# GpSimd waits, at every eighth place from 400 on, for a U row that it issued two places before

## The diff under test

In GpSimd's loop, at s = 400, 408, ..., 520 (16 places), GpSimd first waits until the U rows of place s - 2 have landed, and only then issues the V rows of place s - 13 and the U rows of place s.

```diff
+PACED = 400
...
             for s in range(16 * NG + LAG):
+                if PACED <= s < 16 * NG and s % 8 == 0:
+
+                    pool.wait_ge(s_ld[(s - 2) % RING], 16 * ((s - 2) // RING + 1))
                 if s >= LAG:
                     v_rows_of((s - LAG) // 16, (s - LAG) % 16)
                 if s < 16 * NG:
                     u_rows_of(s // 16, s % 16)
```

## The computation

```python
def chunk(args):                       # xc: tokens, ic: 128 picked experts of each, gc: their gates
    xc, ic, gc = args
    u_sel = u[ic]
    v_sel = v[ic]
    act = jax.nn.gelu(jnp.einsum('cd,ced->ce', xc, u_sel), approximate=False) * gc
    return jnp.einsum('ce,ced->cd', act, v_sel)
```

## Baseline

| what | value |
|---|---|
| time, median of 3 | 1646.51 us |
| the profiled execution: time / span | 1648.82 / 1647.0 us |
| PE / DVE / ACT / POOL busy | 84% / 65% / 25% / 66% |
| DMA moved over the span | 628.90 MB, mean 382 GB/s |
| of it the queue of the gathers | 553.72 MB |
| DMA rate in 1350 to 1600 us | 409 GB/s in each 50 us |
| chain that ended last, by engine | DMA 37%, PE 31%, POOL 14% |

### One profiled run, no edit

How to read it: one execution, slowest core, us unless ns; L and a number is a source line. 1 busy time by engine, 2 the same in 40 slices (tenths; PEclk the granted TensorE clock), 3 DMA queues, 4 the chain that set the end, 5 groups by cost and what they waited for, 6 DMA issues and landing times.

```text
span 1647.0 us, 15189 instructions
## 1 busy us (share of the span) xinstructions
PE 1388.9 (84%) x4334; PEld 652.6 (40%) x4334; DVE 1069.7 (65%) x2780; ACT 411.4 (25%) x971; POOL 1093.5 (66%) x1079
## 2 busy tenths in 40 slices
PE   7989979999876799789888788887999777777777
PEld 3445533356422145333454234443466222222222
DVE  4579676674566675785645675587656666666643
ACT  2233232131221231332222222332312222222211
POOL 1028767677676776687766767677777767777773
PEclk9999989999999999999999999998999999999999
DMA  8169999999999999999999999999999999999998
GB/s 313 51 236 362 405 376 363 390 380 403 406 409 410 409 407 404 407 383 402 406 403 406 409 402 404 406 375 357 405 403 408 409 410 409 409 409 409 409 409 303
DMA packets 192130, 628.90 MB, mean 382 GB/s; under 512 B 19448, under 2 KB 23328, under 8 KB 192048
## 3 DMA queue, kind: packets, MB, share of 16 engines
q0 software_dynamic: 152064, 553.72, 85.5%
q1 hardware_dynamic: 39984, 74.22, 12.3%
HBM read 626.81 MB, written 1.05 MB: 381 GB/s over the span
## 4 chain that ended last, share of the span: by engine, by line
DMA 37%; PE 31%; POOL 14%; DVE 9%; issue 7%; ACT 2%; SPq 0%; POOLq 0%; ACTq 0%; DVEq 0%
DMA arena<-in_peer_v_dram,ids 28%; PE banks L1562 16%; POOL arena L515 14%; DMA arena<-in_peer_u_dram,ids 9%; PE banks L1261 4%; DVE arena L1184 3%; PE banks L1430 3%; PE banks L1398 2%; PE banks L1368 1%; PE banks L1209 1%; PE banks L1400 1%; PE banks L1342 0%; DVE ndex_scores_and_softplus L1034 0%; PE banks L1421 0%; PE banks L1444 0%
## 5 line engine op out<-in xcount | busy, mean ns | idle before, releaser
L1562 PE MATMUL banks<-arena,diagonals 128*128 128x512 f32 (+1 forms) x2096 | 1005.2, 612 | 209.8 <-DMA arena<-in_peer_v_dram,ids 173.6
L515 POOL DMA_INDIRECT arena<-in_peer_v_dram,ids x528 | 547.5, 1037 | 267.7 <-PE banks L1562 167.3
L515 POOL DMA_INDIRECT arena<-in_peer_u_dram,ids x528 | 541.5, 1026 | 273.4 <-issue 153.8
L1562 PEld LDWEIGHTS banks<-arena,diagonals 128*128 128x128 f32 (+1 forms) x2096 | 367.3, 190 | 766.1 <-issue 670.7
L1184 DVE SCALAR_TENSOR_TENSOR arena<-arena,banks 128x1024 f32<-128x1024 f32 x260 | 317.4, 1221 | 249.3 <-DMA arena<-in_peer_u_dram,ids 243.0
L1184 DVE SCALAR_TENSOR_TENSOR arena<-arena,x_rows 128x1024 f32<-128x1024 f32 x268 | 327.7, 1223 | 186.3 <-DMA arena<-in_peer_u_dram,ids 182.2
L788 ACT ACTIVATE diagonals<-ident,activations 128x128 f32<-128x128 f32 x512 | 156.4, 388 | 316.3 <-DVE activations L1161 307.4
L1430 PEld LDWEIGHTS banks<-x_norm_T,weight_blocks 128*128 128x128 f32 x960 | 118.3, 191 | 27.2 <-issue 26.2
L1430 PE MATMUL banks<-x_norm_T,weight_blocks 128*128 128x128 f32 (+1 forms) x960 | 119.9, 278 | 0.6 <-ACT heads_T L659 0.6
L770 ACT ACTIVATE gelu<-dots 128x8 f32<-128x8 f32 x66 | 13.7, 208 | 383.5 <-DVE arena L1184 383.3
L1398 PE MATMUL banks<-weight_blocks,heads_T 128*128 128x512 f32 x128 | 62.8, 607 | 0.1
(11 more groups left out here) (242 smaller groups left out, 904.2 us busy)
## 6 DMA issues: line engine op xcount, KB each, us to landing
weight_blocks<-in_peer_w_q_dram SPq DMA_DIRECT2D x64, 512.0 KB, 8.1
arena<-in_peer_u_dram,ids POOLq DMA_INDIRECT x528, 15.8
arena<-in_peer_v_dram,ids POOLq DMA_INDIRECT x528, 15.8
weight_blocks<-in_a_w_o_dram SPq DMA_DIRECT2D x16, 512.0 KB, 8.8
weight_blocks<-in_b_w_q_dram SPq DMA_DIRECT2D x16, 512.0 KB, 8.3
weight_blocks<-in_b_w_o_dram SPq DMA_DIRECT2D x16, 512.0 KB, 8.1
arena<-in_a_w_in_dram SPq DMA_DIRECT2D x6, 1024.0 KB, 14.0
weight_blocks<-in_kv_w_dram SPq DMA_DIRECT2D x8, 512.0 KB, 8.8
```

What stands on the lines that cost most here:

```text
L515: pool.indirect_dma_start(out=ring[:, slot, :], out_offset=None, in_=table, in_offset=bass.IndirectOffsetOnAxis(ap=ids[:, k:k + 1], axis=0 ...
L1562: ins = mm(bank[:w, 6 + m, :], DG[:, k, :w], ring[:, slot, 512 * m:512 * m + 512], start=first, stop=k == (14 if n == NG - 1 else 15) and ...
```

## A guess before measuring

The prediction took the DMA alone to bound the stretch from place 400: 24 us of idle time at 16 waits, less 4 us given back at the end, makes 20 us more, so 1666 us, between 1645 and 1688.

## Timing with the edit

Slower: a run takes 2.6% more time than it did.

The kernel with the waits takes 1688.48 us (median of 8 runs, 1684.24 to 1693.07) against 1646.16 us (8 runs) before: a ratio of 1.0255, 95% interval 1.0239 to 1.0271. That is 42.3 us more, 2.6 us for each of the 16 waits. The profiled executions have spans of 1683.0 and 1647.0 us, so the traces show 36.0 us of it.

A forecast was written before the change was run, and what follows sets the result against it.

The forecast's parts named there:

- That the DMA sets the pace, that the waits drain it, and that the kernel becomes slower: From place 400: DMA at 409 GB/s bounds, the first wait drains the queue to two gathers; slower by over 0.2%, chance 0.71.
- The DMA then stands idle for 1.5 us at each of 16 waits: At each wait from place 400: 4.1 + 1.24 - 1.28 - 2.56 = 1.5 us of idle DMA, 24 us in all.
- The 4.1 us estimated for a gather alone: At each wait: estimated time for a lone gather, 4.1 us, from a final gather's 6.6 us and a store's 4.7 us.
- Given back: about 4 us: Last three slices: a short queue closes most of the gap between 15.6 us of transfer and 22 us, about 4 us less.
- The sum: Whole kernel: 24 us of idle DMA at the waits less 4 us given back at the end, 20 us more.
- If a lone gather lands within 2.6 us of its issue, the waits leave no idle DMA: At the waits, strongest opposing case: only the shorter tail remains, 1642 us; faster by over 0.2% had chance 0.19.
- That a lost backlog isn't rebuilt: Between two waits: GpSimd issues per 1.24 us, hardly faster than the DMA drains, so sixteen issues regain only 0.6 us.

## Review

### Why the prediction was wrong in size, and where

A gather here is one indirect DMA of 128 rows of 4 KB (512 KB); the dot of a place is VectorE's work on its U rows, the product TensorE's on its V rows.

The main cause: from place 400 on the DMA bounds this kernel (409 GB/s, 1.28 us per gather of 512 KB), and each of the 16 waits lets it run down to two gathers, which is too few. Each costs 2.5 us of DMA time: 39.6 us more between the dot of place 398 and the last dot in the traces, 42.3 us by the medians (1688.48 against 1646.16 us). That the loss is paid per wait, and only because too little is under way when GpSimd goes on, is shown by four kernels:

| waits | gathers under way when the wait ends | more than before, us | per wait, us |
|---|---|---|---|
| 16, for the U row of place s - 1 | 0 | 81.8 | 5.1 |
| 16, for that of s - 2 (the change) | 2 | 42.3 | 2.6 |
| 8, for that of s - 2 | 2 | 19.7 | 2.5 |
| 1, for that of s - 2 | 2 | 1.9 | 1.9 |
| 16, for that of s - 3 | 4 | -0.7 | 0 |

Two gathers more or less are 2.56 us of transfer, and move the time by 2.5 us a wait (from none to two) and by 2.7 us (from two to four), which leaves no loss.

Point by point:

- **That the DMA sets the pace, that the waits drain it, and that the kernel becomes slower** was right. GpSimd issues a gather per 1.24 us and keeps doing so after the wait, so nothing but the unused DMA time is in the sum.
- **"The DMA then stands idle for 1.5 us at each of 16 waits"** is the term that was mis-sized. A wait cost 2.5 us, and not as idle time alone. The idle part was even smaller than said. The 4.1 us estimated for a gather alone came from a final gather taken to land 6.6 us after GpSimd was done with it; but those 6.6 us run from the end of the gather before it. The final one was issued from 1635.52 to 1636.46 and landed at 1641.30, 4.8 us later. At the wait of place 456 a gather with next to nothing ahead of it landed 3.7 us after GpSimd was done with it (issued from 1448.79 to 1449.73, product at 1453.46). With nothing under way at all, in the kernel that waits for the U row of place s - 1, it was 3.7 us too (1444.52 to 1448.21). So the gap was 1.1 us at that wait. What was left out is the way back to full rate: the next five landings came at 2.03 to 1.18 us instead of 1.28, 1.4 us more, and the rate stayed between 287 and 386 GB/s for some 7 us. All sixteen waits show it: by the counts on the gathers' semaphores in the trace, the first landing behind a wait is late by 0.6 us on average, and the sixth by 2.5 us. The estimate took the full rate from the first byte on. It had only the lone latency to go by, and none of the rows that it read shows the DMA starting from nothing.
- **"Given back: about 4 us" at the end**, where the DMA rate falls in the last three slices, was wrong; nothing came back. From the last dot to the end of the span it takes 21.9 us before and 22.2 after. The prediction read the low rate as DMA time that a shorter queue would fill. But the landings keep the pace of the DMA to the end. Thirteen gathers of V rows land behind the last U rows, and VectorE adds the rows of every second one of the last seven itself, as soon as they land. The first and the last of these four additions in its timeline, first before, then after:

```profile
1633.91 1.28 DVE L1200 SCALAR_TENSOR_TENSOR residual<-arena,activations,residual 128x1024 f32<-128x1024 f32 x1 [7.17 <-DMA arena<-in_peer_v_dram,ids]
...
1641.40 1.28 DVE L1200 SCALAR_TENSOR_TENSOR residual<-arena,activations,residual 128x1024 f32<-128x1024 f32 x1 [1.21 <-DMA arena<-in_peer_v_dram,ids]
```

```profile
1669.84 1.28 DVE L1205 SCALAR_TENSOR_TENSOR residual<-arena,activations,residual 128x1024 f32<-128x1024 f32 x1 [7.37 <-DMA arena<-in_peer_v_dram,ids]
...
1677.41 1.28 DVE L1205 SCALAR_TENSOR_TENSOR residual<-arena,activations,residual 128x1024 f32<-128x1024 f32 x1 [1.18 <-DMA arena<-in_peer_v_dram,ids]
```

  Six gathers take 7.49 us before and 7.57 after, 1.25 and 1.26 us each, and all thirteen from the last dot on 16.3 and 16.6 us. TensorE frees the slots for the last five of them, but it isn't what holds them up: the last gather landed 4.8 us (before) and 5.1 us (after) after GpSimd was done with it, against 3.7 for one alone, so it still stood behind others. Why the rate falls all the same can be read from the semaphores: the sixteen counts of the last U rows come spread over 8.3 us before (1616.80 to 1625.05) and over 2.4 us after. That fits 16 DMA engines of which some run out of work early: the rate, a mean over them, falls, while a landing waits for the last. After, where the counts lie closer, the rate holds at 409 GB/s up to the last slice.
- **The sum**: 16 x 1.5 - 4 = 20 us was forecast; 16 x 2.48 + 0.3 = 40 us is what the traces show for the stretch. Both errors pulled the same way, and the median ended 0.5 us above the upper bound of 1688 us.
- **"If a lone gather lands within 2.6 us of its issue, the waits leave no idle DMA"**, the way to the other side: it landed after 3.7 us. Whether the return to full rate would have cost something with no gap at all, no run shows.
- **That a lost backlog isn't rebuilt** was true between two waits, but it is not what costs. With the wait for the U row of place s - 3 the gathers land 6.5 us after issue, as with s - 2 (6.4 us), and the kernel takes 1645.34 us, ratio 1.0000 (0.9989 to 1.0011) to before. A backlog of 16 us buys nothing here over one of four to five gathers.

The Trainium skill, "DMA: Bandwidth & Descriptors", section "Anatomy of one DMA — SWDGE (gpsimd) path", gives a DMA issued by GpSimd about 2.0 us plus its bytes over 436 GB/s; worked out from it, an estimate of 3.2 us for 512 KB. The trace has more, 3.7 us from the end of GpSimd's instruction and 4.7 from its start, and the measurement decides.

What stays open is why the DMA returns to its rate over some seven microseconds and not at once. GpSimd hands it a gather per 1.24 us, about as much as it can move, so it has one or two at a time to work on; a queue as short as that may be slower in itself, which the kernel with four gathers under way doesn't rule out and no run here separates. That the 16 DMA engines come apart on the way back doesn't explain it: over the sixteen waits the first and the last of a gather's sixteen counts lie 1.5 us apart just before the wait and 1.3 us six gathers later, and the middle ones fall as far behind, 2.8 us, as the last, 2.5 us.

### What to carry to other kernels

A wait of the issuing engine on a DMA that it issued a little earlier costs nothing as long as the transfers issued behind that DMA last longer than the way from its landing to the next transfer at full rate; here four gathers (5.1 us) were enough and two (2.6 us) were not. Price such a wait by the gap and by the way back to full rate, and multiply by the number of waits if the issuer is hardly faster than the DMA. A falling DMA rate at the end of a kernel is no reserve before the landings have been timed one by one: here they kept to 1.25 us a gather while the mean rate fell to a third.

### What the hardware showed that was not expected

- After a pause the DMA ran at 287 to 386 GB/s for six to seven microseconds before it was back at 409, whether it had only slowed down (the wait for the U row of place s - 2) or stood for 2.1 us (that of place s - 1), and was shown 70% to over 90% busy in that time.
- Four gathers under way held nearly the full rate, never below 363 GB/s, across a stall of GpSimd of 1.86 us; the median time to landing in that kernel was 6.5 us, against 16 us before for the same time of the whole.
- The sixteen counts of one gather can lie far apart: 8.3 us for the last U rows of the kernel before, against 2.4 us in the kernel with the waits.
- GpSimd's standing time is no measure of the loss: with the wait for the U row of place s - 3 it stood 24.6 us in all at 14 of the waits, and the time didn't change.
